# The linear product u of the gating branch as seven products of halves, on one core

**Trace summary.** One profiled execution on the slowest core, in us unless ns is written; L12 is line 12 of the kernel. 1 busy time (PEld: TensorE's weight loads), 2 busy tenths in 40 slices (PEclk: granted clock), 3 DMA queues, 4 the chain that ended last, 5 costly groups with the idle time before them and its releaser, 6 DMA issues.

```text
span 1599.6 us, 21105 instructions
## 1 busy us (share of the span) xinstructions
PE 1581.2 (99%) x8475; PEld 1313.8 (82%) x8475; DVE 1118.0 (70%) x1512; ACT 730.7 (46%) x1026; POOL 188.3 (12%) x271
## 2 busy tenths in 40 slices
PE   9999999999999999999999999999999999999998
PEld 7877777888888888887788887899888888888888
DVE  7755788669383865657744568578777866878857
ACT  6524575545252524414662155554354433443544
POOL 0001055100000000024500245000000000000000
PEclk9999999999999999999999999999999999999999
DMA  5223353264757556731122221244448347344231
GB/s 192 80 106 126 125 199 158 80 211 132 237 132 236 132 157 161 210 132 57 50 106 79 81 77 53 106 158 159 158 158 263 106 132 245 97 145 158 106 106 53
DMA packets 35312, 218.24 MB, mean 136 GB/s; under 512 B 4688, under 2 KB 7184, under 8 KB 11664
## 3 DMA queue, kind: packets, MB, share of 16 engines
q1 hardware_dynamic: 26320, 174.88, 29.3%
q0 software_dynamic: 4032, 29.36, 9.4%
q10 hardware_dynamic: 4864, 12.66, 2.2%
HBM read 210.57 MB, written 23.10 MB: 146 GB/s over the span
## 4 chain that ended last, share of the span: by engine, by line
PE 86%; DVE 8%; issue 2%; ACT 2%; POOL 1%; DMA 1%; DVEq 0%; ACTq 0%; POOLq 0%
PE bank L860 18%; PE bank L862 17%; PE bank L861 17%; PE bank L1282 3%; PE bank L1283 3%; PE bank L1284 3%; PE bank L908 3%; PE bank L910 3%; PE bank L909 3%; PE bank L1406 2%; PE bank L1405 2%; PE bank L1404 2%; PE bank L1093 1%; PE bank L868 1%; PE bank L1078 1%
## 5 line engine op out<-in xcount | busy, mean ns | idle before, releaser
L860 PE MATMUL bank<-a_hi,w_hi 128*128 128x512 f32 x1096 | 431.9, 394 | 0.6 <-DVE x L2256 0.6
L862 PE MATMUL bank<-a_hi,w_lo 128*128 128x512 f32 x1096 | 427.1, 390 | 0.0
L861 PE MATMUL bank<-a_lo,w_hi 128*128 128x512 f32 x1096 | 426.7, 389 | 0.0
L862 PEld LDWEIGHTS bank<-a_hi,w_lo 128*128 128x128 f32 x1096 | 205.7, 188 | 43.5
L860 PEld LDWEIGHTS bank<-a_hi,w_hi 128*128 128x128 f32 x1096 | 205.9, 188 | 43.0 <-issue 2.3
L861 PEld LDWEIGHTS bank<-a_lo,w_hi 128*128 128x128 f32 x1096 | 205.9, 188 | 40.4 <-issue 0.2
L1531 ACT ACTIVATE w_hi<-w_raw 128x2048 fp32r<-128x2048 f32 x87 | 166.1, 1909 | 152.1 <-DMA w_raw<-in_strips 150.1
L2177 DVE TENSOR_TENSOR w_lo<-w_raw,w_hi 128x2048 fp32r<-128x2048 f32 x84 | 192.6, 2294 | 55.3 <-ACT w_hi L1531 55.1
L1282 PE MATMUL bank<-w_hi,t_hi 128*128 128x512 f32 x280 | 109.3, 390 | 0.1
L1284 PE MATMUL bank<-w_hi,t_lo 128*128 128x512 f32 x280 | 108.9, 389 | 0.0
L1283 PE MATMUL bank<-w_lo,t_hi 128*128 128x512 f32 x280 | 108.9, 389 | 0.0
(11 more groups left out here) (412 smaller groups left out, 3044.0 us busy)
## 6 DMA issues: line engine op xcount, KB each, us to landing
w_raw<-in_strips SPq DMA_DIRECT2D x99, 1024.0 KB, 4.8
a_part<-in_parts SPq DMA_DIRECT2D x25, 1024.0 KB, 7.0
a_part<-in_parts POOLq DMA_DIRECT2D x20, 1024.0 KB, 9.3
fold_raw<-pre SPq DMA_DIRECT2D x8, 1024.0 KB, 4.8
fold_raw<-in_parts SPq DMA_DIRECT2D x6, 1024.0 KB, 4.8
spare<-in_parts SPq DMA_DIRECT2D x5, 1024.0 KB, 16.3
spare<-in_strips SPq DMA_DIRECT2D x5, 1024.0 KB, 4.8
seg_in<-cum_kept ACTq DMA_DIRECT2D x16, 256.0 KB, 3.4
```

The costliest lines, as they stand in the source:

```text
L860: mm(ps[:, :], w_hi[slot][:, k, cols], hi[:, k, :], start=(k == 0), stop=False)
L861: mm(ps[:, :], w_hi[slot][:, k, cols], lo[:, k, :], start=False, stop=False)
L862: return mm(ps[:, :], w_lo[slot][:, k, cols], hi[:, k, :], start=False, stop=(k == kt - 1))
```

**Old kernel.**

- time, median of 3 runs: 1601.29 us (1601.12 to 1601.40)
- profiled execution: its time, its span: 1601.48 us, 1599.6 us
- TensorE (PE) busy: 1581.2 us, 99% of the span
- VectorE (DVE) busy: 1118.0 us, 70%
- ScalarE (ACT) busy: 730.7 us, 46%
- GpSimd (POOL) busy: 188.3 us, 12%
- matmuls of u and of other plain products, 512 columns (high by high): 1096, 394 ns each
- matmuls of a branch product, 256 columns (one of its three kinds): 112, 283 ns each
- high part of a strip on ScalarE: 1909 ns
- low part of a strip on VectorE: 2294 ns
- load of a strip, from issue to landing: 4.8 us (median)
- the chain that ended last: PE 86%, DVE 8%, issue 2%, ACT 2%

**Computes.**

```python
h = rmsnorm_2(x, norm_mix_g[i])
z = jnp.einsum('bsd,dc->bsc', h, w_in[i])
uv = jax.nn.gelu(z[..., :o1])
z_u, z_v = uv[..., :GMLP_WIDTH], uv[..., GMLP_WIDTH:]      # u and zv, 1024 columns each
q = z[..., o1:o1 + FOX_WIDTH]                              # q, k, v, forget gates follow
...
a = gmlp_spatial_gating(z_u, z_v, gmlp_ln_g[i], gmlp_ln_b[i], gmlp_w_s[i], gmlp_b_s[i])   # z_u * (W_s layernorm(z_v) + b_s)
b = forgetting_attention(q, k, v, f_logit, b_f[i])         # 16 heads, in two halves: 2a, 2b
y_a = jnp.einsum('bsc,cd->bsd', a, w_branch_a[i])
y_b = jnp.einsum('bsc,cd->bsd', b, w_branch_b[i])
merged = gate_a * y_a + gate_b * y_b
```

**Modification.** u is computed by Strassen's scheme in its seven-product form: the 1024 input features and the 1024 output features are cut in halves, and so are the 512 tokens, and seven products of 512 by 512 weight blocks with blocks of 512 features by 256 tokens replace eight. Three of the products use a plain activation block, four use a sum or difference of blocks; three use a plain weight block (one of four that now lie with the other quartered weights in DRAM), four use a sum.

- The four weight sums are made in DRAM in the first phase of the kernel: strips 5 to 8 are each followed on the load queue by a copy of one block, and GpSimd's queue adds the second block with accumulating DMAs before its other work.
- During attention 2a, the activations (high plus low part) are put together in the buffer of x by one load and one accumulating DMA; VectorE makes four differences in place, in the steps 16, 20, 24 and 28 of the attention; ScalarE makes their high parts at its end, and VectorE their low parts after it.
- u takes seven strips instead of four. Five strips (the last four of u and the first of the next phase) are loaded into buffers apart from the slots once attention 2a is done.
- The seven products go to pairs of PSUM banks that begin at 2, 0, 6, 2, 6, 0, 6: products 3 to 6 add onto banks that hold earlier ones; ScalarE copies two products out, VectorE forms the remaining sums, scales three blocks by the norm's factor in a separate pass, and ScalarE's gelu works on blocks of half the features by half the tokens.

```diff
-PHASES += [("qk2a", 4), ("v2a", 2), ("zv", 4), ("u", 4), ("qk2b", 4), ("v2b", 2), ("gate_b", 4), ("gate_a", 4)]
+PHASES += [("qk2a", 4), ("v2a", 2), ("zv", 4), ("u", 7), ("qk2b", 4), ("v2b", 2), ("gate_b", 4), ("gate_a", 4)]
...
+U_COPY_STRIP = 5
+U_QUAD = [(0, 0), (1, 0), (0, 0), (0, 1), (1, 1), (1, 1), (0, 1)]
+U_SUM = {1: 1, 2: 2, 4: 3, 6: 4}
+U_SOURCE = [(0, 0), 0, 2, (1, 0), 1, 3, (1, 1)]
+U_BANK = [2, 0, 6, 2, 6, 0, 6]
 PHASES += [(name, 7) for name in FOLD] + [("out2", 4)]
 PHASES += [("up0", 8), ("down0", 7), ("up1", 8), ("down1", 7), ("up2", 6), ("down2", 4), ("ple", 1), ("gate", 4)]
...
+        pre = nc.dram_tensor("pre", (4, 3, P, KT * STRIP), F32, kind="Internal").ap()
+        u_stage = [sb(f"u_stage{j}", [P, KT, STRIP], at=at) for j, at in enumerate((work, work + 2048, work + 12800))]
+        u_sum_lo = sb("u_sum_lo", [P, KT, T], F32R, at=place["x"])
+        u_first = sb("u_first", [P, W4, T // 2], at=B_HI)
+        u_seventh = sb("u_seventh", [P, W4, T // 2], at=B_HI + 2048)
+        u_diff = [sb(f"u_diff{h}", [P, 2, T // 2], at=B_HI + 1024 + 2048 * h) for h in range(2)]
...
                     source = FOLD_SOURCE[i]
                     sp_eng.dma_start(flat(fold_at(s)), pre[source, f] if isinstance(source, int) else fold_part(f, source)).then_inc(fold_loaded[n % 3], 16)
                     continue
+                if s in U_STRIPS:
+                    source = U_SOURCE[U_STRIPS[s]]
+                    source = pre[source, 2] if isinstance(source, int) else fold_part(2, source)
+                else:
+                    source = d["strips"][STRIP_AT[s]]
+                if s in STAGED:
+                    n = STAGED[s]
+                    if n == 0:
+                        sp_eng.wait_ge(pv_done, 2 * 2 * HEADS8)
+                    elif n >= 3:
+                        sp_eng.wait_ge(*low_ready(s - (3, 2)[n - 3]))
+                    sp_eng.dma_start(flat(staged_at(s)), source).then_inc(u_loaded[n % 3], 16)
+                    continue
                 if s >= W_SLOTS:
                     sp_eng.wait_ge(unit_done, 2 * (s - W_SLOTS) + 2)
-                sp_eng.dma_start(w_raw[j].rearrange("p k n -> p (k n)"), d["strips"][STRIP_AT[s]]).then_inc(raw_loaded[j], 16)
+                if s == FIRST["u"]:
+                    sp_eng.wait_ge(summed, SUMMED0)
+                sp_eng.dma_start(flat(w_raw[j]), source).then_inc(raw_loaded[j], 16)
+                if 0 <= s - U_COPY_STRIP < len(PRE_SUMS):
+                    kind = s - U_COPY_STRIP
+                    sp_eng.dma_start(pre[kind, 2], fold_part(2, PRE_SUMS[kind])).then_inc(copied[0], 16)
+                if s == FIRST["zv"] + 2:
+                    sp_eng.wait_ge(spilled, 32)
+                    sp_eng.dma_start(x, a_hi.bitcast(F32)).then_inc(x_loaded[0], 16)
                 if s == FIRST["out2"] + 2:
...
+            pool.wait_ge(copied[0], 16 * 4)
+            for kind, other in enumerate((fold_part(2, (1, 1)), fold_part(2, (0, 1)), pre[0, 2], pre[2, 2])):
+                if kind >= 2:
+                    pool.wait_ge(summed, 16 * kind)
+                pool.dma_start(pre[kind, 2], other, accum_op=ALU.add, max_dma_last_dim=8192).then_inc(summed, 16)
             for c in range(TT):
...
+                    if call == "2a" and n == 8:
+                        pool.wait_ge(x_loaded[0], 48)
+                        pool.dma_start(by_columns_of(x), by_columns_of(a_lo.bitcast(F32)), accum_op=ALU.add, max_dma_last_dim=8192).then_inc(summed, 16)
             def add_part(kind, f):
                 if f == 0:
-                    pool.wait_ge(summed, 16 * (4 * FF_SEVEN + (0, 0, 4, 6)[kind]))
+                    pool.wait_ge(summed, SUMMED0 + 16 * (4 * FF_SEVEN + (0, 0, 4, 6)[kind]))
                 if f == 0 and kind in (0, 2):
                     pool.wait_ge(copied[kind // 2], COPIED0[kind // 2] + 16 * 4)
                 other = (fold_part(f, (1, 1)), fold_part(f, (0, 1)), pre[0, f], pre[2, f])[kind]
...
-            def after_u(j):
-                if j == 0:
-                    pe.wait_ge(key_masked, 2)
+            def shift_sums():
+                pe.wait_ge(key_masked, 2)
+                for h in range(2):
+                    last = mm(bank[4 + h][:, :], ones, ws_t[:, 4 * h:4 * h + 4, :].rearrange("p g t -> p (g t)"),
+                              start=True, stop=True)
+                last.then_inc(spatial_done, 1)
+            def u_bank(i, h):
+                if i == 0:
+                    pe.wait_ge(maxed, TILE0["2a"] + TILES)
+                elif i == 1:
+                    pe.wait_ge(act_evac, EVAC0["zv"] + FILLS["zv"])
+                elif i == 2:
+                    pe.wait_ge(att_out, 2 * HEADS8)
+                elif i in (3, 5):
+                    pe.wait_ge(u_snapped, U_SNAPPED0 + (0 if i == 3 else 2) + h + 1)
+                else:
+                    pe.wait_ge(dve_evac, EVAC0["u"] + (0 if i == 4 else 4) + h + 1)
+            def u_products():
+                for i in range(7):
+                    s = FIRST["u"] + i
+                    slot = s % W_SLOTS
+                    hi, lo = (quad(buf, *U_QUAD[i]) for buf in ((b_lo, u_sum_lo) if i in U_SUM else (a_hi, a_lo)))
+                    pe.wait_ge(strip_split, s + 1)
+                    if i in U_SUM:
+                        pe.wait_ge(four_lo, U_SUM[i])
                     for h in range(2):
-                        last = mm(bank[4 + h][:, :], ones, ws_t[:, 4 * h:4 * h + 4, :].rearrange("p g t -> p (g t)"),
-                                  start=True, stop=True)
-                    last.then_inc(spatial_done, 1)
-            stream("u", feature_k, A, after=after_u)
+                        u_bank(i, h)
+                        for e in range(2):
+                            ps = bank[U_BANK[i] + h][:, e * (T // 2):(e + 1) * (T // 2)]
+                            cols = slice((2 * h + e) * P, (2 * h + e + 1) * P)
+                            for k in range(W4):
+                                mm(ps, w_hi4[slot][:, k, cols], hi[:, k, :], start=(e == 0 and k == 0 and i < 3), stop=False, skip_group_check=True)
+                                mm(ps, w_hi4[slot][:, k, cols], lo[:, k, :], start=False, stop=False, skip_group_check=True)
+                                last = mm(ps, w_lo4[slot][:, k, cols], hi[:, k, :], start=False, stop=(k == W4 - 1), skip_group_check=True)
+                        last.then_inc(unit_done, 1)
+                    if i == 0:
+                        shift_sums()
+            u_products()
             def spatial(g):
                 if g == 0:
                     pe.wait_ge(ln_ready, TT)
...
+                    if call == "2a" and n >= slots - 2:
+                        u_sum_high(n - slots + 2)
                     if not causal and (n in (15, 23, 31) or n == slots + 1):
                         split_first((n - 8) // 8)
...
                             hi_half(FIRST[phase] + i, part)
+            def u_sum_high(n):
+                part = ((1, 0), (0, 0), (1, 1), (0, 1))[n]
+                if n == 0:
+                    act.wait_ge(scored, TILE0["2a"] + TILES)
+                    act.wait_ge(u_sum, U_SUM0 + 4)
+                run(quad(b_lo, *part), quad(x, *part), ACT.Copy).then_inc(four_hi, 1)
+            def split_high(s):
+                act.wait_ge(u_loaded[STAGED[s] % 3], staged_count(s))
+                act.wait_ge(unit_done, 2 * (s - W_SLOTS) + 2)
+                run(w_hi[s % W_SLOTS], staged_at(s), ACT.Copy).then_inc(hi_split, 1)
+            def u_keep(buf, i):
+                for h in range(2):
+                    act.wait_ge(unit_done, 2 * (FIRST["u"] + i) + h + 1)
+                    run(buf[:, 2 * h:2 * h + 2, :], bank[U_BANK[i] + h][:, :].rearrange("p (e t) -> p e t", e=2),
+                        ACT.Copy).then_inc(u_snapped, 1)
+            def u_gelu(t, j):
+                part = quad(by_tiles(u_t), t, j)
+                run(part, part, ACT.Gelu_apprx_tanh).then_inc(ug, 1)
             def split_first(m):
                 act.wait_ge(att_out, 2 * m + 2)
@@ -1911,21 +2043,30 @@
                 zt = zv_tok[:, t * D:(t + 1) * D]
                 run(zt, zt, ACT.Gelu_apprx_tanh, accum_out=stats[:, 0, t:t + 1]).then_inc(zv_gelu, 1)
             hi(FIRST["u"] + 2)
+            split_high(FIRST["u"] + 3)
             act.wait_ge(ln_step, 1)
             for t in range(TT):
                 if t >= 2:
                     act.wait_ge(ln_sq, t - 1)
                 run(sq_wide[t % 2], zv_tok[:, t * D:(t + 1) * D], ACT.Square, bias=stats[:, 1, t:t + 1],
                     accum_out=stats[:, 0, 4 + t:5 + t]).then_inc(ln_sq, 1)
+            split_high(FIRST["u"] + 4)
+            u_keep(u_first, 0)
             act.wait_ge(ln_step, 2)
             run(stats[:, 2, 0:4], stats[:, 1, 4:8], ACT.Sqrt).then_inc(ln_std, 1)
-            hi(FIRST["u"] + 3)
-            for m in range(KT):
-                act.wait_ge(dve_evac, EVAC0["u"] + m + 1)
-                ut = u_t[:, m * T:(m + 1) * T]
```

(151 more changed lines are left out.)

1 line of the change is left out of this document (removed).

**Forecast.** The prediction took TensorE to bound u, by matmul count and step. Its terms, -3.5 + 1.2 + 0.6 = -1.7 us, gave 1599.6 us; no range was stated beyond a contrary case of about 1605 us.

**Effect.**

| | before | changed |
|---|---|---|
| time, median of 5 runs | 1601.40 us (1601.12 to 1601.70) | 1607.87 us (1607.36 to 1608.56) |
| profiled execution: time, span | 1601.48, 1599.6 us | 1607.36, 1605.6 us |

A forecast was written before the change was run, and what follows sets the result against it.

The forecast's parts named there:

- The step that failed: Attention 2a: four differences of 1.22 us in VectorE's in-order stream bring 1 to 1.5 us of new TensorE waits.
- the sum: Whole kernel: -3.5 for u's matmuls, +1.2 for attention 2a, +0.6 for other waits, giving -1.7 us.
- The rival that was named: Attention 2a: x's accumulating DMA lands late, VectorE stands at step 16, u waits for strips; about 1605 us, no chance given.
- The step of the narrow matmuls: In u: 0.120 us per 256-column matmul, as in the branch product, against 0.228 us for 512 columns.
- 3.5 us less 0.6 of waits: In u: 336 matmuls (40.3 us) replace 192 (43.8 us), at most 3.5 us removed; some tenths of waits, by u's end.

**Why the prediction was wrong.**

The prediction said 1599.6 us, a gain of 1.7 us; measured were 1607.87 us against 1601.40, a loss of 6.5 us.

**The main cause.** The change put two costs into attention 2a that the forecast had too small or not at all. The larger is a late strip. While attention 2a runs, a 1 MB strip of zv's weights is loaded beside a 2 MB accumulating DMA that puts the activations together in x. The strip lands 13.7 us after its issue instead of 4.9, ScalarE stands 3.7 us for it, and because ScalarE works in order, the attention's probabilities stand behind it; TensorE waits, and its granted clock is 0.69 in 5 us after. The head of the attention in which this happens, from the VectorE instruction that puts its q in place to the same one of the next head, takes 13.06 us instead of 8.68, a loss of 4.4 us. With the four differences that VectorE makes for u shrunk to 2 columns per tile, the stop stays: that head takes 12.95 us, and the kernel 1604.32 us against 1601.59. With the two transfers into x cut from 2 MB to 32 KB as well, in the same places, the strip lands in 4.9 us, that head takes 8.91 us, and the kernel 1600.51 us against 1601.30. The second cost is the four differences themselves: from the end of that head to the last matmul of the values, where the later three of them stand, 2.6 us more were lost.

**Where the bytes meet.** The strip is issued on the load queue, the accumulating DMA on GpSimd's, and still one slowed the other. The Trainium skill, in "DMA: Bandwidth & Descriptors", section "Issuing engines are not separate DMA queues", says that transfers run on the same 16 DMA engines and interleave, whichever engine started them. This trace agrees: 4.9 us alone, 13.7 us beside the accumulating DMA, both landing within a fraction of a microsecond of each other. From 758 to 770 us, while both ran, the mean busy share of the DMA engines was 1.00 (window of the changed kernel: start:end, length, busy times of PE, PEld, DVE, ACT and POOL, clock, DMA share, GB/s):

```profile
758.00:770.00 12.00, 11.31 (x70) 9.68 (x71) 7.22 (x23) 6.13 (x16) 9.15 (x16) 1.00 1.00 228
```

The two take about as long together as one after the other: 17.6 us from the first issue to the last landing, against 13.8 for the accumulating DMA issued early enough to run nearly alone plus 4.9 for a strip, 18.7. That the time is lost on the engines themselves, rather than at the memory, no run here separates.

**The step that failed.** "I put 1 to 1.5 us of new TensorE waits there", for attention 2a (1.2 us of the sum). The stage lost 7.4 us: from the mark of one of its first heads (745 us) to the last value matmul it took 73.30 us instead of 65.89 (windows, columns as above, before and changed):

```profile
745.02:810.91 65.89, 63.92 (x374) 53.35 (x373) 47.89 (x122) 40.81 (x103) 37.58 (x57) 1.00 0.14 49
```

```profile
745.11:818.41 73.30, 66.80 (x374) 54.06 (x373) 52.28 (x126) 42.77 (x105) 41.40 (x57) 0.98 0.28 72
```

TensorE's idle time in it grew from 2.0 to 6.5 us, and the same 374 matmuls were busy 2.9 us longer. Two errors are in that step. First, the 2 MB transfer was weighed only as something that VectorE might wait for. What it delayed was another transfer that the same stage needed, and that term was left out of the sum. The mean DMA share of the stage before, 0.13, does not show this, because the transfers come in bursts: it was 0.61 from 758 to 763 us, when the strip was loaded, and 0.00 from 763 to 770. Second, the four differences of 1.22 us were taken to hide for the most part. With the accumulating DMA issued at step 4 of the attention in place of 8 (1604.97 us against 1601.59), so that no stop covers the first of them, the four stretches between the marks of the heads that hold them take 0.59, 1.08, 0.97 and 0.57 us more than before, 3.2 of their 4.9 us; with the differences shrunk as well, these stretches are within 0.04 us of before. VectorE's busy share, 50.93 of 70 us, suggested gaps; but the chain of the kernel before already ran through VectorE and ScalarE in these heads, not through TensorE (start, length, what):

```profile
763.17 0.68 DVE q_blk L2314
...
764.53 0.45 DVE pt_lo_2a L2336
765.02 0.69 DVE k_blk L2314
765.73 0.69 DVE score_2a L2326
```

VectorE's idle times there are waits for results that go round through ScalarE and TensorE, so a pass put into its in-order stream lengthens the round.

**The rival that was named** (the accumulating DMA lands late, VectorE stands for it, about 1605 us) had the right transfer and came near the time, but it had the wrong victim: VectorE did not wait for x, ScalarE waited for a strip. In part VectorE's wait was only hidden behind that stop. With the transfers cut to 32 KB VectorE began its first difference at 769.3 us, from the same mark of the head (763.65 us), and the 2 MB landed at 771.4; by these two numbers it would, as an estimate, have stood some 2 us for x had the strip been in time.

**What was right.** The step of the narrow matmuls: 256 columns step at 0.119 us in u, where 0.120 was forecast. The saving was there, but smaller. From the first matmul of u to the first of the spatial mixing the stretch fell from 50.81 to 48.79 us, by 2.0 us (windows, columns as above, before and changed):

```profile
811.02:861.83 50.81, 50.81 (x222) 41.35 (x222) 22.75 (x30) 26.98 (x36) 0.00 (x0) 1.00 0.29 104
```

```profile
818.52:867.31 48.79, 48.00 (x366) 45.55 (x366) 38.53 (x43) 34.65 (x39) 0.00 (x0) 1.00 0.47 173
```

The forecast was 3.5 us less 0.6 of waits. TensorE's busy time fell by 2.8 us and it stood 0.8, nearly all of it in front of the third product, whose strip's low part VectorE had not finished; where the other 0.7 us of the 3.5 went was not looked for:

```profile
832.70 0.38 PE L1450 MATMUL bank<-b_lo,w_hi 128*128 128x256 f32 x1 [0.75 <-DVE w_lo L2318]
```

The weight sums in the first phase cost nothing that shows: TensorE is busy 98.62 us of the first 100 in both kernels, and the same VectorE instruction of attention 2a starts at 737.72 us before and at 737.64 after.

**The account.** 7.4 us lost in attention 2a, 2.0 us gained in u, and 0.4 us lost at the end (from the first matmul of the last gate to the end of the span 34.05 us before, 34.46 after) make +5.8; the span grew by 6.0 us. The 0.4 us come after the last store is issued; they show in the spans of all changed kernels with a trace but the one with the DMA at step 6, and their cause was not looked for. Also open is how much faster the kernel would be with both costs moved elsewhere: with the accumulating DMA issued two steps earlier and the differences shrunk to 2 columns per tile it took 1602.31 us against 1601.62. With the transfers cut to 32 KB as well it was 0.8 us under the kernel before, with an interval that includes no difference, so the times do not show that u as seven products makes this kernel faster at all.

**What to carry to other kernels.**

Before a large transfer is put beside a stage, look up when the stage's own next load is due and whether an in-order engine stands in front of it: here a strip that landed 9 us late cost the whole chain behind that engine 4.4 us, though the mean DMA share of the stage before was 0.13. A pass added to an engine that lies on a latency chain can cost most of its length (here 3.2 of 4.9 us), though the engine is busy only seven tenths of the time. Where a product with fewer multiplications saves 2 us, making its extra operands must cost less than that, and the saving is to be read from the step between narrow matmuls (0.120 us for 256 columns against 0.228 for 512), not from the count of multiplications.

**What the runs showed of the hardware.**

An accumulating transfer of 2 MB between two SBUF buffers took 13.8 us nearly alone, against 4.9 us for 1 MB from DRAM: by the byte 1.4 times as long. Beside a strip it took 17.3 to 17.6 us. The plain transfer of 2 MB took 12.3 to 12.5 us, but in every run it was issued 0.4 us behind a strip, which then took 6.4 to 6.7 us, so its time alone is not known. TensorE's granted clock fell after a stretch in which it was busy 2.44 of 5 us. The Trainium skill, in "TensorE: Matmul & The Clock Gate", section "What's actually happening", says that the clock has just the two levels and that idleness brings the lower one; this trace agrees in that the mean of 0.69 in the 5 us behind the stop lies between them, and that the clock is back at 1.00 in the 5 us after.
